# Two steps moved in a hybrid attention and mixture-of-experts layer: row tiles turned by transposing transfers, router columns in four column groups

## The chip, the cores and the metric

The kernel runs on the 8 cores of one Trainium2 chip. Each core computes half of the tokens of one of four sequences; the cores send nothing to one another. The metric is device time in microseconds of the slowest core, and smaller is better.

## What is computed

One encoder layer over x, 4 sequences of 4096 tokens with 1024 features. Cut to what matters here:

```
h = rmsnorm(x, g_attn)
q_d, k_d, v_d, q_f, k_f, v_f, f_logit = split(h @ w_in)     # 1024 -> 3080 columns
A = rmsnorm(differential_attention(rope(q_d), rope(k_d), v_d), g_diff)   # 4 heads
B = forgetting_attention(q_f, k_f, v_f, cumsum(log_sigmoid(f_logit)))    # 8 heads
x = x + concat(A, B) @ w_out
hm = rmsnorm(x, g_ffn)
router = hm @ [router_group_w, router_expert_w]             # 1024 -> 4 + 16 columns
x = x + top2_experts_in_top1_group(hm, router)              # 16 experts, silu(gate) * up, down
return rmsnorm(x, g_final)
```

## The kernel before

A core holds 2048 own tokens as queries and all 4096 tokens of its sequence as keys, in a row order of its own. Rows come in tiles of 128, four tiles are a block, and two blocks share one block of queries. Every engine's instructions are written out by hand, in order, with semaphores between the engines. SyncE issues most loads and stores, GpSimd the casts of expert weights and the gathers. The stages, with their times in the trace of core 1, are:

1. The sweep (0 to 247 us) norms all 32 row tiles, turns each (tokens on partitions become features on partitions, in `hT`), and projects keys, queries and values of the differential attention.
2. The differential attention (247 to 516 us).
3. The projections of the forgetting attention from `hT` (516 to 656 us).
4. The forgetting attention (656 to 966 us), in whose gaps TensorE does the output projection, the router and the tables of which token goes to which expert; their rest follows until 1035 us.
5. The experts and the last norm (1035 to 1402 us).

**The sweep.** `fetch(n)` on SyncE loads row tile n of x, 512 KB in f32, into one of three buffers `xt`. ScalarE's `squares(n)` sums its squares and takes the root. VectorE's `scaled(n)` writes the normed bf16 row tile to one of two buffers `hb` and raises `hb_ok`. TensorE's `turn(n)` (line 651) makes eight 128x128 transposes of it into bank 0, and VectorE's `evacuated(n)` (line 577) copies them into `hT` and raises `hT_ok`. The first four row tiles are handled one by one; from then on those of block b+1 are prepared while TensorE projects block b. A block has four slots (`tt` 0 to 3) for its keys: in each, `half_of` multiplies 128 key columns with the block's 512 tokens, `move_head` permutes a rotated head, `values` projects one row tile's values (eight products of 512 columns and eight of 8), and `turn` turns one row tile of the next block. Even blocks have four more slots for the queries of two blocks, without `values` and without `turn`. At `tt == 0` TensorE waits for the whole block's rows in `hT`. VectorE's loop has `scaled`, `turned_by` (two products of a projected half with the rope tables `ct` and `sn`) and `evacuated` for each slot. GpSimd subtracts and adds those products to `rot` (lines 645 and 646) and then issues one transfer that casts expert weights (`turn_weights`). SyncE's `fetch(n)` waits for `hb_ok` of row n-3, and `trig` loads rope tables once their buffer has been used.

**The forgetting attention.** `order_work` (line 108) is a planner that runs when the kernel is built. It has for each job a cost in us, the jobs that it needs, and for those that fill TensorE's gaps an urgency. From these it lays down the order of each engine's jobs. Among the filling jobs are `m` (columns of w_out with the router's), `x` and `back` (the router's share of the residual x), `o`, `project`, `logit`, `rank` and `tell`. For each pair of row tiles n, `turned_x` on SyncE loads x turned, in two halves `xT[h]`, each of four groups of 128 features by 256 tokens in f32. Eight `x` jobs (`route_x`, line 1611) multiply them with the 20 router columns `grw` into partitions 0 to 19 of a bank; VectorE's `keep_g` copies the 20 rows to `GT`, and `route_back` multiplies them with a 20x20 identity `idf`, so that tokens are on partitions. `keep_x` copies this to `Lall`, and `log` adds the rest.

Of the kernel before, what the change touches and what calls it, by code (L numbers as in the profile page):

```python
# [8 lines left out]
BF16 = mybir.dt.bfloat16  # L9
# [98 lines left out]
def order_work(units, steps, last_of):  # L108
# [28 lines left out]
    for p in range(16):  # L137
# [3 lines left out]
        if p % 2 == 0:  # L141
            n = p // 2
            for h in range(2):
                job("SP", ("xt", n, h), 0.5, [("x", n - 1, 4 * h + 3)] * (n >= 1))
            for k in range(8):
                job("PE", ("x", n, k), 0.48, [("x", n, k - 1)] * (k >= 1) + [("xt", n, k // 4)] * (k % 4 == 0) + [("back", n - 1)] * (n >= 1 and k == 0), 2 * n + 0.2)
            job("DVE", ("keep_g", n), 0.45, [("x", n, 7)] + [("keep_x", n - 1)] * (n >= 1))
            job("PE", ("back", n), 0.7, [("keep_g", n)], 2 * n + 0.1)
            job("DVE", ("keep_x", n), 0.25, [("back", n)])
# [96 lines left out]
def build():  # L246
# [47 lines left out]
    with ExitStack() as es:  # L294
# [21 lines left out]
        turned16 = [sem(es, "turned16_%d" % i) for i in range(4)]  # L316
# [15 lines left out]
        def turn_weights(e, k):  # L332
# [4 lines left out]
            e.dma_start(out=dst[ex * 128:(ex + 1) * 128, cols], in_=w[ex][:, cols]).then_inc(turned16[ex % 4], 16)  # L337
# [60 lines left out]
        with ExitStack() as pf:  # L398
# [14 lines left out]
            with ExitStack() as ph:  # L413
# [3 lines left out]
                with ExitStack() as sw:  # L417
# [23 lines left out]
                    hT_ok = sem(sw, "hT_ok")  # L441
                    idb_in = sem(sw, "idb_in")
# [41 lines left out]
                    with nc.Block(no_gpsimd_drain=True) as block:  # L484
                        @block.sync
                        def _(e):
                            def fetch(n):
                                if n >= 3:
# [25 lines left out]
                            for blk in range(8):  # L514
                                for n in range(4 * blk + 7, min(4 * blk + 11, 32)):
                                    fetch(n)
                                if blk + 2 < 8:
                                    trig(blk + 2)

# [49 lines left out]
                        def _(e):  # L569
                            def scaled(n):  # L570
                                e.wait_ge(rooted, n + 1)
                                e.reciprocal(out=ss[:, n:n + 1], in_=ss[:, n:n + 1]).then_inc(rs_ok, 1)
# [36 lines left out]
                            for blk in range(8):  # L609
# [6 lines left out]
                                for tt, (k, half) in enumerate(((k0, 0), (k0, 1), (k1, 0), (k1, 1))):  # L616
# [3 lines left out]
                                    if ahead:  # L620
                                        evacuated(nx + tt)
# [28 lines left out]
                        def _(e):  # L650
# [44 lines left out]
                            for blk, tt in slots:  # L695
                                heads = placed[(blk, tt)]
                                if tt == 0:
                                    e.wait_ge(hT_ok, 4 * blk + 4)
# [7 lines left out]
                                if tt < 4:  # L706
                                    if blk:
                                        values(4 * blk + tt)
                                    if blk + 1 < 8:
                                        turn(4 * blk + 4 + tt)  # L710
# [15 lines left out]
                gT = lasting[:, 160:168]  # L726
                rbb = lasting[:, 168:188]
                grw = lasting[:, 188:348].rearrange("p (c n) -> p c n", c=8)
                g3 = lasting[:, 348:588].bitcast(BF16).rearrange("p (c n) -> p c n", c=8)
# [1566 lines left out]
```

## Time and profile before

| | us |
|---|---|
| median of 3 runs | 1408.8 |
| their range | 1403.63 to 1411.68 |
| the profiled execution | 1403.5 |
| its span on the slowest core (1) | 1402.0 |
| the spans of the other cores | 1376.9 to 1397.5 |

| engine, core 1 | busy us | share of the span |
|---|---|---|
| TensorE matmul | 1166.1 | 83% |
| ScalarE | 758.7 | 54% |
| VectorE | 713.7 | 51% |
| TensorE weight load | 653.1 | 47% |
| GpSimd | 431.5 | 31% |

The span counts from the first to the last instruction of a core. An engine's busy time leaves out its waits and its issuing of transfers. A matmul's end is modelled, so consecutive matmuls overlap in the records; what one costs in a stream is read from the start of the next. "Idle before" a group of instructions is the time that its engine stood still, with the releaser, the instruction that ended the wait. The granted clock is the share of full speed that TensorE was allowed. SyncE's queue is written SPq; its durations are those of issuing a transfer, not of moving it.

### The profile page before, as it was taken

To read this page: it belongs to the slowest core of one execution; us is meant where nothing else is said; L and a number is where in the kernel's file an instruction comes from. 1 tells how busy PE (TensorE), PEld (TensorE's weight loads), DVE (VectorE), ACT (ScalarE), POOL (GpSimd) and SP (SyncE) were. 2 spreads that over 40 slices of the span, in tenths; PEclk is the share of its full clock that TensorE was granted. 3 is DMA by queue.
4 is the path that set the end of the run, shared out by engine and by line. 5 is a ranking of instruction groups with operands and counts; after the bars stand their busy time and mean duration, and the time that the engine had idled before them with its cause. 6 is when DMAs were issued, how large, how long until landed. Compare 5 with 4: busy or idle time off the path is not lost. (4 is left out here: it accounts for less than half of the span.)

```text
span 1402.0 us, 31999 instructions; the slowest of 8 cores (1376.9 to 1402.0 us)
## 1 busy us (share of the span) xinstructions
PE 1166.1 (83%) x11249; PEld 653.1 (47%) x11249; DVE 713.7 (51%) x1601; ACT 758.7 (54%) x1038; POOL 431.5 (31%) x496
## 2 busy tenths in 40 slices
PE   2599999899999999998999889988739999997300
PEld 1244444566666654444554445444324556665200
DVE  2466674365656565113546366687643333332288
ACT  1244353899999972224999899984111222221132
POOL 0234344111111111112113243444552555564210
PEclk9799999899999999999999999999859999999755
DMA  7555553565566566667677865863155889899497
GB/s 176 155 135 122 136 136 39 80 81 79 74 80 82 72 83 91 89 81 104 140 138 121 153 93 94 151 137 84 46 188 189 268 291 305 278 296 314 142 325 318
DMA packets 70591, 209.04 MB, mean 149 GB/s; under 512 B 11788, under 2 KB 12572, under 8 KB 61856
## 3 DMA queue, kind: packets, MB, share of 16 engines
q0 software_dynamic: 50816, 153.14, 53.1%
q1 hardware_dynamic: 19616, 53.80, 12.3%
q8 instruction: 98, 1.61, 0.5%
q14 instruction: 61, 0.50, 0.2%
HBM read 240.73 MB, written 84.41 MB: 232 GB/s over the span
## 5 line engine op out<-in xcount | busy, mean ns | idle before, releaser
L1286 ACT ACTIVATE s_PTf<-pair 128x1024 bf16<-128x1024 f32 (+1 forms) x288 | 268.8, 1003 | 26.1 <-PE pair L380 13.1
L361 ACT ACTIVATE s_PT<-pair 128x1024 bf16<-128x1024 f32 (+1 forms) x288 | 261.5, 1036 | 5.7 <-PE pair L380 5.2
L380 PE MATMUL pair<-s_QT,s_KT 64*128 64x256 bf16 (+1 forms) x2304 | 226.9, 273 | 22.3 <-ACT s_PTf L1286 13.4
L959 PE MATMUL bank<-s_V,s_PT 128*128 128x129 bf16 x2240 | 177.4, 222 | 6.0 <-DVE s_PT L371 6.0
L959 PEld LDWEIGHTS bank<-s_V,s_PT 128*128 128x128 bf16 x2240 | 128.1, 98 | 64.9 <-issue 64.4
L380 PEld LDWEIGHTS pair<-s_QT,s_KT 64*128 64x128 bf16 x2304 | 75.7, 94 | 121.6 <-issue 87.2
L1556 PE MATMUL bank<-s_Vp,s_PTf 128*128 128x65 bf16 x2240 | 121.2, 197 | 11.2 <-DVE s_PTf L371 5.0
L326 PE MATMUL bank<-s_Oflat,s_hT 128*128 128x512 bf16 x512 | 123.4, 386 | 4.1 <-DVE s_hT L579 4.1
L1556 PEld LDWEIGHTS bank<-s_Vp,s_PTf 128*128 128x128 bf16 x2240 | 87.2, 99 | 72.0 <-issue 71.8
L1751 ACT ACTIVATE s_sg<-pair 128x288 f32<-128x288 f32 (+7 forms) x64 | 28.2, 443 | 126.1 <-PE pair L326 95.0
L1339 DVE TENSOR_TENSOR s_Vp<-s_V,s_eb 128x1040 bf16<-128x1040 bf16 (+1 forms) x80 | 94.7, 1220 | 2.3 <-PEq L782 2.1
L337 POOL DMA_DIRECT2D wd_scratch<-wd x64 | 33.5, 523 | 183.7 <-ACT s_PT L361 69.8
L326 PE MATMUL bank<-s_wdb,s_aT 128*128 128x512 bf16 (+3 forms) x368 | 83.3, 379 | 2.3 <-DVE s_Oflat L1934 1.1
L337 POOL DMA_DIRECT2D wg_scratch<-wg x64 | 33.5, 525 | 166.1 <-ACT s_PT L361 88.6
L1756 DVE TENSOR_TENSOR s_aT<-s_sg,pair 128x288 bf16<-128x288 f32 (+7 forms) x64 | 31.7, 496 | 103.3 <-PE pair L326 83.7
L326 PEld LDWEIGHTS bank<-s_Oflat,s_hT 128*128 128x128 bf16 x512 | 50.4, 99 | 66.3 <-issue 8.2
L337 POOL DMA_DIRECT2D wu_scratch<-wu x64 | 34.5, 540 | 151.6 <-ACT s_PT L361 71.2
L371 DVE TENSOR_TENSOR s_PT<-s_PT,s_eb 128x768 bf16<-128x768 bf16 x64 | 39.2, 624 | 77.3 <-ACT s_PT L361 75.3
L371 DVE TENSOR_TENSOR s_PTf<-s_PTf,maskf_top 128x768 bf16<-128x768 bf16 x64 | 41.5, 651 | 70.4 <-ACT s_PTf L1286 70.4
L828 ACT ACTIVATE s_V<-bank 128x512 bf16<-128x512 f32 x32 | 19.2, 599 | 93.0 <-PE bank L326 93.0
L909 DVE CAST s_KT<-pair 128x512 bf16<-128x512 f32 x32 | 21.8, 690 | 88.5 <-PE pair L326 88.1
L645 POOL TENSOR_TENSOR s_rot<-s_eb 128x512 bf16<-128x512 f32 x24 | 31.1, 1296 | 108.5 <-DVE s_eb L593 92.4
(302 smaller groups left out, 1931.8 us busy)
## 6 DMA issues: line engine op xcount, KB each, us to landing
s_Oflat<-xb SPq DMA_DIRECT2D x36, 512.0 KB, 4.9
wg_scratch<-wg POOLq DMA_DIRECT2D x64, 256.0 KB, 5.3
wu_scratch<-wu POOLq DMA_DIRECT2D x64, 256.0 KB, 5.1
wd_scratch<-wd POOLq DMA_DIRECT2D x64, 256.0 KB, 5.2
s_xT<-xT SPq DMA_DIRECT2D x16, 512.0 KB, 5.9
out<-s_xgT SPq DMA_DIRECT2D x16, 512.0 KB, 9.3
hm_scratch<-s_hmb SPq DMA_DIRECT2D x16, 256.0 KB, 2.3
s_wdb<-ys_scratch POOLq DMA_DIRECT2D x4, 1024.0 KB, 23.2
```

Of the source, the lines that this page charges most:

```text
L326: last = e.matmul(out=out_ap, lhsT=l, rhs=r, start=(k == 0), stop=(k == n - 1))
L337: e.dma_start(out=dst[ex * 128:(ex + 1) * 128, cols], in_=w[ex][:, cols]).then_inc(turned16[ex % 4], 16)
L361: e.activation(out=PT[:, g % RING, :].rearrange("p (z n) -> p z n", z=2)[:, :, 0:n], in_=pairs[g % 2][:, :].rearrange("p (z n) -> p z n", ...
L371: e.tensor_tensor(out=v, in0=v, in1=mk.unsqueeze(1).broadcast_to([128, 2, n]), op=ALU.min).then_inc(s["masked"], 1)
L380: mm = e.matmul(out=banks[2 * (g % 2) + z][:, k * 256:(k + 1) * 256 - q0], lhsT=KT[64 * z:64 * z + 64, kb // 8, st["d"], (kb % 8) * 128:(k ...
L645: e.tensor_tensor(out=rot[k % 2][0][:], in0=tAc, in1=tBs, op=ALU.subtract).then_inc(roped, 1)
L959: mm = e.matmul(out=banks[4 + 2 * (u % 2) + z][:, q * 129:(q + 1) * 129], lhsT=PT[:, g % RING, at0:at0 + 128], rhs=V[:, st["kb"] + k, st[" ...
L1286: e.activation(out=PT[:, g % RINGF, :].rearrange("p (z n) -> p z n", z=2)[:, :, 0:n], in_=pairs[g % 2][:, :].rearrange("p (z n) -> p z n", ...
L1339: e.tensor_tensor(out=Vp[u % 2][:, k0:k1, :].rearrange("p n (z w) -> p n z w", z=2), in0=V[:, k0:k1, d, :].rearrange("p n (z w) -> p n z w ...
L1556: mm = e.matmul(out=banks[4 + u % 2][:, o0:o0 + 65], lhsT=PT[:, g % RINGF, at0:at0 + 128], rhs=Vp[u % 2][:, st["kb"] + k, z * 65:(z + 1) * ...
L1751: e.activation(out=sg[gq % 2][:, 0:n], in_=banks[0 if gq % 2 == 0 else 2][:, 0:n], func=AF.Silu).then_inc(s["silued"], 1)
L1756: e.tensor_tensor(out=aT[b2][:, ft, 0:n], in0=sg[gq % 2][:, 0:n], in1=banks[1 if gq % 2 == 0 else 3][:, 0:n], op=ALU.mult).then_inc(s["act ...
```

## The change

In the sweep, row tiles from the fifth on are no longer turned by TensorE and copied by VectorE. SyncE issues eight transposing transfers for each, from `hb` to `hT`, each of 128 rows by 128 bf16 columns, in the order of its queue ahead of the fetch that waits for the same row. Two semaphores `hT_in`, for even and odd row tiles, count them. VectorE's `scaled(n)` waits until the transfers of row n-2 have landed, since they read the same `hb`, and TensorE waits at the start of each block after the first until all its rows have.

In the forgetting attention, a pair of row tiles has two `x` jobs in place of eight. Each job has four products, one for each group of features, with the router's columns padded with zeros to 32, into partitions 0 to 31, 32 to 63, 64 to 95 and 96 to 127 of the bank. `GT` takes all 128 partitions, and the identity, four times one above another, adds the four groups up in `route_back`. The planner's costs say 0.55 us a job in place of 0.48.

Small things go with it: the buffers `rwl`, `gT`, `rbb`, `grw` and `g3` lie elsewhere in `lasting`, with one clearing of `grw`; `idf` is the first constant loaded and counted with `xT`; two semaphores in place of four count the weights' casts.

```diff
@@ -141,10 +141,10 @@
             for h in range(2):
-                job("SP", ("xt", n, h), 0.5, [("x", n - 1, 4 * h + 3)] * (n >= 1))
-            for k in range(8):
-                job("PE", ("x", n, k), 0.48, [("x", n, k - 1)] * (k >= 1) + [("xt", n, k // 4)] * (k % 4 == 0) + [("back", n - 1)] * (n >= 1 and k == 0), 2 * n + 0.2)
-            job("DVE", ("keep_g", n), 0.45, [("x", n, 7)] + [("keep_x", n - 1)] * (n >= 1))
+                job("SP", ("xt", n, h), 0.5, [("x", n - 1, h)] * (n >= 1))
+            for h in range(2):
+                job("PE", ("x", n, h), 0.55, [("x", n, h - 1)] * h + [("xt", n, h)] + [("back", n - 1)] * (n >= 1 and h == 0), 2 * n + 0.2)
+            job("DVE", ("keep_g", n), 0.45, [("x", n, 1)] + [("keep_x", n - 1)] * (n >= 1))
             job("PE", ("back", n), 0.7, [("keep_g", n)], 2 * n + 0.1)
@@ -439,6 +439,7 @@
+                    hT_in = [sem(sw, "hT_in%d" % i) for i in range(2)]
@@ -484,8 +485,18 @@
                         def _(e):
+                            def turn_rows(n):
+                                e.wait_ge(hb_ok, n + 1)
+                                if n >= 6:
+                                    e.wait_ge(hT_in[n % 2], 128 * ((n - 4) // 2))
+                                for c in range(8):
+                                    e.dma_start(out=hT[:, c, n * 128:(n + 1) * 128], in_=hb[n % 2][:, c * 128:(c + 1) * 128],
+                                                transpose=True).then_inc(hT_in[n % 2], 16)
+
                             def fetch(n):
-                                if n >= 3:
+                                if n >= 7:
+                                    turn_rows(n - 3)
+                                elif n >= 3:
                                     e.wait_ge(hb_ok, n - 2)
@@ -516,6 +527,8 @@
                                     trig(blk + 2)
+                            for n in range(29, 32):
+                                turn_rows(n)
 
@@ -569,6 +582,8 @@
                                 e.wait_ge(rooted, n + 1)
+                                if n >= 6:
+                                    e.wait_ge(hT_in[n % 2], 128 * ((n - 4) // 2))
                                 e.reciprocal(out=ss[:, n:n + 1], in_=ss[:, n:n + 1]).then_inc(rs_ok, 1)
@@ -617,8 +632,6 @@
                                     turned_by(k, half)
-                                    if ahead:
-                                        evacuated(nx + tt)
                                 if blk % 2 == 0:
@@ -694,8 +707,9 @@
                                 heads = placed[(blk, tt)]
-                                if tt == 0:
-                                    e.wait_ge(hT_ok, 4 * blk + 4)
+                                if tt == 0 and blk:
+                                    for i in range(2):
+                                        e.wait_ge(hT_in[i], 256 * blk)
                                 if (blk, tt) == (0, 4):
@@ -706,8 +720,6 @@
                                         values(4 * blk + tt)
-                                    if blk + 1 < 8:
-                                        turn(4 * blk + 4 + tt)
                                 if len(heads) > 1:
@@ -723,10 +735,10 @@
                 rwl = lasting[:, 0:160].rearrange("p (c n) -> p c n", c=8)
-                gT = lasting[:, 160:168]
-                rbb = lasting[:, 168:188]
-                grw = lasting[:, 188:348].rearrange("p (c n) -> p c n", c=8)
-                g3 = lasting[:, 348:588].bitcast(BF16).rearrange("p (c n) -> p c n", c=8)
+                gT = lasting[:, 640:648]
+                rbb = lasting[:, 648:668]
+                grw = lasting[:, 240:496].rearrange("p (c n) -> p c n", c=8)
+                g3 = lasting[:, 0:240].bitcast(BF16).rearrange("p (c n) -> p c n", c=8)
 
@@ -940,7 +952,8 @@
                             step(e.tensor_tensor(out=temp[:], in0=rwl, in1=gT.unsqueeze(2).broadcast_to([128, 8, 20]), op=ALU.mult))
-                            step(e.tensor_copy(out=grw, in_=temp[:]))
+                            step(e.memset(grw, 0.0))
+                            step(e.tensor_copy(out=grw[:, :, 0:20], in_=temp[:]))
                             three_parts(e, step, g3, temp[:])
@@ -1197,6 +1210,7 @@
 
+                            e.dma_start(out=idf[:], in_=identf_d).then_inc(xT_in[0], 16)
                             for job in order["SP"]:
@@ -1208,7 +1222,6 @@
                                 if job[0:3] == ("xt", 0, 1):
-                                    e.dma_start(out=idf[:], in_=identf_d).then_inc(const_in, 16)
                                     e.dma_start(out=gbf[:], in_=g_ffn.broadcast_to([128, 1024])).then_inc(const_in, 16)
@@ -1226,7 +1239,7 @@
                                 if p == 0:
-                                    e.wait_ge(const_in, 16 * 8)
+                                    e.wait_ge(const_in, 16 * 7)
                                 e.wait_ge(rooted, p + 1)
@@ -1379,7 +1392,7 @@
                                 e.wait_ge(x_done, 3 * n + 2)
-                                e.tensor_copy(out=GT[n % 2][0:20, :], in_=bank[0:20, 0:256]).then_inc(x_kept, 1)
+                                e.tensor_copy(out=GT[n % 2][:], in_=bank[:, 0:256]).then_inc(x_kept, 1)
 
@@ -1435,7 +1448,7 @@
                                     if m == 0:
-                                        e.wait_ge(const_in, 16 * 8)
+                                        e.wait_ge(const_in, 16 * 7)
                                     e.wait_ge(ranked, m + 1)
@@ -1608,19 +1621,17 @@
 
-                            def route_x(n, c, bank):
-                                if c % 4 == 0:
-                                    e.wait_ge(xT_in[c // 4], 16 * (n + 1))
-                                mm = e.matmul(out=bank[0:20, 0:256], lhsT=grw[:, c, :], rhs=xT[c // 4][:, c % 4, :], start=(c == 0), stop=(c == 7))
-                                if c % 4 == 3:
-                                    mm.then_inc(x_done, 1)
+                            def route_x(n, h, bank):
+                                e.wait_ge(xT_in[h], 16 * (n + 1 if h else n + 2))
+                                for j in range(4):
+                                    mm = e.matmul(out=bank[32 * j:32 * j + 32, 0:256], lhsT=grw[:, 4 * h + j, :], rhs=xT[h][:, j, :],
+                                                  start=(h == 0), stop=(h == 1))
+                                mm.then_inc(x_done, 1)
 
                             def route_back(n, bank):
-                                if n == 0:
-                                    e.wait_ge(const_in, 16 * 8)
                                 e.wait_ge(x_kept, 2 * n + 1)
                                 for q in range(2):
-                                    mm = e.matmul(out=bank[:, 256 + 20 * q:276 + 20 * q], lhsT=GT[n % 2][0:20, 128 * q:128 * q + 128], rhs=idf[0:20, :],
+                                    mm = e.matmul(out=bank[:, 256 + 20 * q:276 + 20 * q], lhsT=GT[n % 2][:, 128 * q:128 * q + 128], rhs=idf[:],
                                                   start=True, stop=True, skip_group_check=True)
@@ -2239,7 +2250,7 @@
         "perm": _perm(),
-        "identf": np.eye(128, 20, dtype=f32),
+        "identf": np.tile(np.eye(32, 20, dtype=f32), (4, 1)),
         "identb": np.eye(128, dtype=f32).astype(ml_dtypes.bfloat16),
 ...
         "rk": _ranking(),

```

## Rows read from the trace of the kernel before

**Rows 1.** The cores: span and mean granted TensorE clock.
```profile
core 1: 1402.0 us, clock 0.934
```

**Rows 2.** Windows, core 1: length, busy PE, PEld, DVE, ACT, POOL, PEclk, DMA share, GB/s.
```profile
98.00:148.00 50.00, 46.06 (x314) 23.79 (x315) 32.17 (x51) 21.98 (x45) 21.19 (x19) 1.00 0.59 142
...
656.00:966.00 310.00, 279.90 (x3896) 148.00 (x3897) 191.19 (x322) 281.17 (x326) 101.76 (x116) 0.97 0.72 128
966.00:1035.00 69.00, 42.37 (x311) 22.68 (x307) 44.40 (x119) 13.71 (x32) 38.77 (x28) 0.79 0.21 72
```

**Rows 3.** Timeline of PE, blocks 2 and 3: start, us, instruction, count, idle before, releaser.
```profile
98.38 1.89 PE L326 MATMUL pair<-s_hT,s_wK 128*128 128x512 bf16 x8 [1.19 <-DVE s_hT L579]
...
102.47 0.61 PE L657 MATMUL pair<-s_identb,s_hb 128*128 128x128 bf16 x8
102.91 0.59 PE L326 MATMUL pair<-s_rot,s_zt 128*128 128x512 bf16 x2
...
117.39 1.89 PE L326 MATMUL pair<-s_hT,s_Oflat 128*128 128x512 bf16 x8
...
125.59 1.89 PE L326 MATMUL pair<-s_hT,s_wK 128*128 128x512 bf16 x8
...
147.75 1.89 PE L326 MATMUL pair<-s_hT,s_wK 128*128 128x512 bf16 x8 [1.19 <-DVE s_hT L579]
```

**Rows 4.** Waits of PE, 98 to 148 us: us in total, times, longest.
```profile
PE pair L326 <- DVE s_hT L579: 2.4, 2, 1.2
PE pair L657 <- DVE s_hb L574: 2.4, 5, 1.1
```

**Rows 5.** Timeline of SyncE's queue: a fetch of the sweep, then two constants.
```profile
96.40 0.33 SPq L490 DMA_DIRECT2D s_Oflat<-xb  x1
...
659.00 0.76 SPq L1213 DMA_DIRECT2D s_tri<-ustrict  x1
659.80 0.73 SPq L1214 DMA_DIRECT2D s_tri<-onesb  x1
```

**Rows 6.** Timeline of SyncE's queue at the start of the kernel.
```profile
9.26 3.50 SPq L509 DMA_DIRECT2D s_tri<-tri  x1
12.80 1.42 SPq L510 DMA_DIRECT2D s_onesf<-onesf  x1
```

**Rows 7.** The page, part 6: a transfer's count, KB each, us to landing.
```profile
hm_scratch<-s_hmb SPq DMA_DIRECT2D x16, 256.0 KB, 2.3
```

**Rows 8.** Timeline of DVE: the first row normed in block 3.
```profile
128.63 1.28 DVE L574 SCALAR_TENSOR_TENSOR s_hb<-s_Oflat,s_ss 128x1024 bf16<-128x1024 f32 x1
```

**Rows 9.** Waits of all engines, 56 to 256 us: the products wait for GpSimd.
```profile
DVE s_eb L592 <- POOL s_rot L646: 37.2, 19, 3.4
```

**Rows 10.** Timeline of PE after the last exponential.
```profile
975.26 2.77 PE L1614 MATMUL bank<-s_xT,lasting_top 128*20 128x256 f32 x12
...
991.49 3.63 PE L1614 MATMUL pair<-s_xT,lasting_top 128*20 128x256 f32 x16
...
1002.62 3.57 PE L1598 MATMUL bank<-s_wo,s_OTt 128*128 128x512 bf16 x8 [0.16 <-DVE s_OTt L1363]
```

**Rows 11.** Timeline of PE in the forgetting attention, one x job among scores and values.
```profile
695.08 0.61 PE L1614 MATMUL bank<-s_xT,lasting_top 128*20 128x256 f32 x2
695.62 0.39 PE L380 MATMUL pair<-s_QT,s_KT 64*128 64x256 bf16 x4
695.95 0.42 PE L1556 MATMUL bank<-s_Vp,s_PTf 128*128 128x65 bf16 x8
```

**Rows 12.** Waits of ACT, 656 to 966 us: us in total, times, longest.
```profile
ACT s_PTf L1286 <- PE pair L380: 13.1, 19, 4.0
ACT s_PTf L1286 <- PE bank L1556: 10.4, 6, 3.6
```

**Rows 13.** SyncE's DMA queue, packets, MB, share: 656 to 690 us, then 0 to 320.
```profile
q1 hardware_dynamic: 1587, 2.26, 24.6%
...
q1 hardware_dynamic: 8352, 22.55, 23.5%
```

## What the change is expected to do, put down before it was run

> **What bounds the kernel now.** I read the spans of the cores first: the slowest sets the time, and its profiled execution lasts 1402.0 us from first to last instruction and 1403.5 us in all [rows 1]; the median of the three runs is 1408.8, 5.3 above. All sums are made against 1403.5, and 5.3 is added at the end. Next I read the windows by stage. In the two that the change touches, the sweep (a pair of blocks, 98 to 148 us) and the second attention (656 to 1035 us), TensorE is busy 46 of 50 us and 280 of 310 us, so both are near its pace [rows 2]. No later stage waits for a clock or for a transfer that was started at a set time, so what a stage gains or loses reaches the end.
>
> The order of TensorE's work in one pair of sweep blocks shows where the sweep's time goes. The even block starts at 98.38, its queries at 117.39, the odd block at 125.59, the next even block at 147.75: 27.2 and 22.2 us, 49.4 a pair [rows 3]. In a pair TensorE turns eight row tiles, each holding it 0.44 us (102.47 to 102.91), 3.5 us together. Its waits for the normed rows and for their copy add 2.4 + 2.4 us in 50 [rows 4], of which two waits of 1.2 stand at the starts of two even blocks, so 3.6 a pair. Without turns and waits a pair is 49.4 - 3.5 - 3.6 = 42.3 us: 24.5 even, 17.4 odd.
>
> **Part one: what leaves.** From the second block on, 28 row tiles lose 8 transposes and one VectorE copy each. VectorE's copy hides under TensorE's work. TensorE would win up to 7.1 us a pair, some 25 us over the sweep, if nothing new were late.
>
> **Part one: what comes.** SyncE issues 8 transposing transfers a row tile, 224 in all, ahead of the fetch of x that shares its queue. Queued behind SyncE's wait and these issues are that fetch and, at each block's end, the rope tables. VectorE's `scaled(n)` now waits until row n-2 has landed. Behind it on VectorE stand the products of `turned_by`; for them wait GpSimd's rotation and, two jobs later, TensorE's bank. Above all TensorE's `tt == 0` of a block waits until the last of its four rows has landed. Before an odd block the queries (8.2 us) cover that; before an even block there is no cover.
>
> No row of before shows a transposing transfer, so I bound its price by SyncE's plain ones. On an idle queue one costs 0.33 us of SyncE [rows 5]. Two transfers of just this shape, 128 rows of 256 B, cost 0.76 and 0.73 us where they stand one behind another [rows 5]. With the queue backed up at the start two plain ones cost 3.50 and 1.42 us [rows 6]. I take 0.76: same bytes, same rows, a burst. A short transfer lands 2.3 us after its issue at best [rows 7]; I take that for the landing.
>
> The sum for an even block: a row costs SyncE 8 x 0.76 + 0.33 for the fetch + 0.2 for waits = 6.6 us, against 4.4 us of TensorE's work for it. The first row is already being issued when the block starts, so the last has landed at 4 x 6.6 + 0.6 = 27.0 us. That is no change (27.2). For an odd block: VectorE normed the first row 4.3 us after the block's start (128.63 + 1.28, against 125.59) [rows 3, 8], as it had the queries' products to do and waits for GpSimd there (37.2 us of such waits in 200 [rows 9]); without the turns those come about 2.3 us earlier, so 2.0. Then 2.0 + 26.4 + 2.3 = 30.7 us against 22.2: 8.5 us worse. Three odd blocks are followed by another block: +26 us. The last block has no rows ahead and stays as it is, and so does the first, whose own rows TensorE still turns.
>
> A longer odd block leaves TensorE idle for 30.7 - 17.4 = 13 us. After idle time its clock is low: the same eight 128x512 matmuls take 1.89 us in the sweep and 3.57 us after a wait in the end of the second attention, where the mean granted clock is 0.79 [rows 2, 3, 10]. One such group costs 1.7 us; I take 2.5 for each restart, some 8 us for three. **Part one: +34 us.** It decides by the price of a transfer: with 0.66 us the two parts cancel.
>
> **Part two: the router's x columns.** Before, each of 8 pairs of row tiles has 8 jobs, each a f32 product with 20 stationary columns that is recorded as two matmuls and holds TensorE 0.54 us (695.08 to 695.62) [rows 11]: 64 x 0.54 = 34.6 us. After, two jobs of four products each, in four groups of 32 columns. If the four run side by side a job costs about what one product does, 16 x 0.54 = 8.6 us: 26 us less. If they run one after another nothing is won: the bounds are 0 and -26. That TensorE can overlap partial matmuls the scores show: four of 64 rows by 256 columns take 0.33 us to the next instruction, under the 0.43 us that 1024 columns need at 2.4 GHz [rows 11]. How much of 26 us lies on the path: ScalarE's exponentials run almost without gaps and lost 13.1 + 10.4 us to TensorE in the 310 us to 966 [rows 12]. Then TensorE alone sets the pace until 1002, with x jobs among it: 6 jobs at 975.26 (12 records) take 2.8 us, 8 at 991.49 (16 records) 3.6 [rows 10]; with 8 more between 958 and 968, 44 records in all, it is 10 us; three quarters go, 7.5. Of the 23.5 us before that I count a fifth, 4.5, since the jobs stand in gaps that the exponentials leave. The planner (`order_work`) also orders the rest anew, which I can't cost and hold in the bounds. **Part two: -12 us**, between 0 and -22. The zeroing of `grw`, the larger evacuation into `GT` (the same 256 columns) and the constants' new order are single instructions beside others: nothing. The weights' semaphores, two for four, change no wait: nothing.
>
> **Forecast.** 1403.5 + 34 - 12 = 1425.5; as a median 1431. Its own range is 1410 to 1465.
>
> **The rivals.** (1) *Quick transfers*, on the other side: SyncE issues each in 0.33 us. A row then costs it 3.2 us, TensorE stays the bound in even blocks, 2.7 us better in each of four, and an odd block ends with the last row's landing, VectorE's norm at about 16.4 + 2.6 + 2.3 = 21.3 against 22.2. Sweep -13, with part two -25: 1384. For it: SyncE's fetches in the sweep do cost 0.33. Against it: eight in a row are a burst, and bursts in the trace are dearer [rows 5, 6]. (2) *Backed-up transfers*: each holds SyncE 1.42 us, as the plain one behind a full queue did [rows 6]. A row costs 11.9 us; even blocks 48.2 (+21.0, four), odd ones 47.6 (+25.4, three), together +160, restarts of the clock in seven blocks +17, part two -12: 1574. For it: DMA engines are already 0.59 busy in the sweep [rows 2]. Against it: the backed-up rows are from the start, with a 1 MB load beside them. The Trainium skill's "VectorE: DVE Perf Modes", section "The three transpose paths", gives 1309 ns for a 128x128 bf16 tile by the DMA crossbar against 390 on TensorE, and no row here shows whether such times add up in one queue. By that figure, if they add up, the time would be 1549 (11.0 us a row, even blocks +17.4, odd ones +21.8). The skill's "Advanced Engine Details and Errata", "X-Bar Transpose (TRN2)", says that transposing DMAs are as fast as regular ones, which would leave the sum at the price of a plain burst. (3) *The DMA engines become the bound.* From 656 to 690 us SyncE's queue moved 1587 packets, 1232 of them short, in 24.6% of 16 engines' 34 us, 134 us. At 0.144 us for a large packet (the mean of the first 320 us: 8352 packets in 23.5%) a short one took 0.067 us [rows 13]. A row tile of 1024 such packets is 4.3 us of 16 engines, eight are 34 us a pair, on top of 0.59 x 49.4 = 29: 63 against 49.4. Over 3.5 pairs +49, with restarts and part two: 1453. (4) *Near the crossing*: 0.6 to 0.7 us a transfer, parts cancel, 1402 to 1416. (5) *The column groups don't overlap*: part two is 0 and each case 12 us later; about one in six, within each case's range.
>
> **How the numbers follow.** Chances: the forecast 0.37, quick 0.22, backed-up 0.22, DMA engines 0.10, near the crossing 0.09. The range must take in both outer cases, for without either one more than 2 in 10 is left out: 1383 to 1590. A measurement of this kernel can tell 0.5%, 7 us, from no change. Faster by more: 0.22, the quick case. Within: 0.09. Slower by more: 0.69.
>
> **What would show it.** In the profile after: SyncE's issue times of the transposing transfers at 0.7 to 0.8 us each, and 6 to 7 us a row; waits of TensorE on a DMA into `hT`, at each even block's start and about 13 us long; the sweep ending some 34 us later; x jobs at some 0.5 to 0.6 us a job of four products, and about 25 us less TensorE time in the second attention. The forecast is wrong if a transfer costs SyncE 0.5 us or less (the odd block then stays near 22 to 24 us), if one costs over 1 us (even blocks grow too), or if the stage between the last exponential and the gathers isn't shorter.

## The result, and the profile after

The changed kernel takes 1551.8 us (median of 4 runs, 1548.7 to 1570.2) against 1408.8. The ratio measured over the executions is 1.105, with a 95% interval of 1.097 to 1.113; the two medians alone give 1.102. The prediction said slower, by 1.6%; it is 10.5%. Executions of e1 and of some others on this chip were disturbed, mostly in the experts, the profiled ones of e1, e2, e7 and e9 among them; where no ratio is given below (e1, e3, e4, e8), the lengths of the stages carry the reading.

Stage lengths in us, mean of the eight cores, in each kernel's profiled execution (the sweep ends with the first exponential of the differential attention; "attention" is from the first exponential of the forgetting attention to the last, "rest" from there to the experts' first turned tile):

| kernel | sweep | attention | rest | both | experts |
|---|---|---|---|---|---|
| before | 242.8 | 308.3 | 73.1 | 381.4 | 355.3 |
| after | 384.8 | 322.7 | 65.1 | 387.8 | 362.0 |
| e1, part one alone | 384.1 | 307.7 | 73.0 | 380.7 | 366.8 |
| e2, part two alone | 239.9 | 318.0 | 65.3 | 383.2 | 368.1 |
| e3, plain copies | 288.9 | 307.3 | 73.1 | 380.4 | 356.0 |
| e4, two transfers a row tile | 247.8 | 305.9 | 72.6 | 378.5 | 358.1 |
| e5, one transfer a row tile | 252.8 | 308.4 | 72.8 | 381.2 | 356.6 |
| e8, e5 without tiles 4 to 7 | 245.0 | 306.6 | 74.0 | 380.6 | 356.9 |
| e7, e8 without 11, 19, 27 | 234.3 | 308.1 | 73.9 | 382.0 | 363.1 |
| e6, e2 with later x jobs | 243.2 | 311.3 | 66.0 | 377.3 | 352.8 |
| e10, e2 in the old order | 242.3 | 306.6 | 74.1 | 380.7 | 357.0 |
| e9, e7 with e6 | 234.0 | 314.5 | 66.2 | 380.6 | 360.7 |
| e11, e7 with e10 | 236.2 | 305.6 | 75.0 | 380.6 | 355.6 |

Each row is one execution. Unchanged sweeps lie at 240 to 243, and the two middle stages together, where no edit touches them, at 378.5 to 382.0, so differences of some 3 us are noise. The differential attention (267) and the projections (144) are the same in all, within 1 us. The experts, which no kernel here touches, scatter by more than part two is worth.

The slowest core after, in the profiled execution (before: [rows 1]), and then SyncE's DMA queue on the page (packets, MB, share), which answers to [rows 13]. Its packets fill 13.5% of the time of 16 engines:

```profile
core 5: 1568.6 us, clock 0.884
```

```profile
q1 hardware_dynamic: 55456, 61.16, 13.5%
```

The window of the sweep (columns as in [rows 2]): TensorE is busy 147 of 290 us, at 0.76 of its clock; the DMA engines are less busy than before (0.47 against 0.59).

```profile
60.00:350.00 290.00, 146.79 (x782) 64.41 (x782) 91.75 (x137) 68.97 (x138) 61.44 (x60) 0.76 0.47 100
```

The line of the transposing transfers (count, then shortest, median and longest issue in ns), who waited for them, and the timeline of SyncE's queue. This answers to [rows 5, 6]:

```profile
L493 SPq DMA_TRANSPOSE s_hT<-s_hb x224: 1083/1202/2654, 47.2 to 354.0; - x112
...
  PE pair L326: 137.4, 7
  DVE s_ss L587: 87.5, 15
...
DMA to landing us min/median/max: 2.3/2.6/10.8
```

```profile
58.61 9.82 SPq L493 DMA_TRANSPOSE s_hT<-s_hb  x8
68.48 0.57 SPq L501 DMA_DIRECT2D s_Oflat<-xb  x1
69.20 9.80 SPq L493 DMA_TRANSPOSE s_hT<-s_hb  x8
79.05 0.56 SPq L501 DMA_DIRECT2D s_Oflat<-xb  x1
79.76 9.79 SPq L493 DMA_TRANSPOSE s_hT<-s_hb  x8
```

SyncE issues without a gap: 10.6 us a row tile. TensorE's block starts (answering to [rows 3]) come every 44.4 us, odd and even alike, four times 10.6 and the rope tables:

```profile
90.92 3.47 PE L326 MATMUL pair<-s_hT,s_wK 128*128 128x512 bf16 x8 [14.58 <-DMA s_hT<-s_hb]
135.33 3.46 PE L326 MATMUL pair<-s_hT,s_wK 128*128 128x512 bf16 x8 [25.90 <-DMA s_hT<-s_hb]
...
224.37 3.31 PE L326 MATMUL pair<-s_hT,s_wK 128*128 128x512 bf16 x8 [26.29 <-DMA s_hT<-s_hb]
268.52 3.42 PE L326 MATMUL pair<-s_hT,s_wK 128*128 128x512 bf16 x8 [15.00 <-DMA s_hT<-s_hb]
```

On the mean of the cores the first block takes 48.2 us in place of 28.7, the three odd ones before another block 45.1 in place of 22.0, and the even ones after the first 44.5 in place of 27.2. The last block, without rows ahead, is 2 us longer.

In the forgetting attention of core 1, the four products of an x job take 0.57 us to the next instruction, where one took 0.54 [rows 11]; but one of the jobs starts after a wait for its load:

```profile
807.32 0.64 PE L1627 MATMUL bank<-s_xT,lasting_top 128*32 128x256 f32 x8 [0.93 <-DMA s_xT<-xT]
807.89 0.39 PE L380 MATMUL pair<-s_QT,s_KT 64*128 64x256 bf16 x4
...
823.69 1.08 PE L1627 MATMUL bank<-s_xT,lasting_top 128*32 128x256 f32 x8 [10.49 <-DMA s_xT<-xT]
```

TensorE stands 10.5 us, and ScalarE's next exponential comes after 11.2 us of idle time. In all, ScalarE's waits for scores rise from 13.1 us [rows 12] to 35.3, while those for `bank`, the other 10.4 us of [rows 12], fall to 1.4:

```profile
ACT s_PTf L1299 <- PE pair L380: 35.3, 26, 11.2
```

### The profile page after: what moved, and what is told of

It is laid out like the page before. It is cut to its first block and busy times, and to the rows that moved or that the text cites. A ratio compares the mean times of both kernels' runs of the same rounds, so it can differ in the third digit from the quotient of the medians.

```text
span 1568.6 us, 31723 instructions; the slowest of 8 cores (1525.9 to 1568.6 us)
## 1 busy us (share of the span) xinstructions
PE 1153.0 (74%) x11025; PEld 639.2 (41%) x11025; DVE 699.4 (45%) x1574; ACT 760.2 (48%) x1038; POOL 423.6 (27%) x496
## 3 DMA queue, kind: packets, MB, share of 16 engines
q1 hardware_dynamic: 55456, 61.16, 13.5%
## 5 line engine op out<-in xcount | busy, mean ns | idle before, releaser
L380 PE MATMUL pair<-s_QT,s_KT 64*128 64x256 bf16 (+1 forms) x2304 | 230.8, 277 | 28.5 <-ACT s_PTf L1299 21.2
L326 PE MATMUL pair<-s_hT,s_wK 128*128 128x512 bf16 x128 | 41.2, 482 | 137.4 <-DMA s_hT<-s_hb 137.4
L1569 PE MATMUL bank<-s_Vp,s_PTf 128*128 128x65 bf16 x2240 | 125.8, 200 | 11.2 <-issue 6.2
L550 ACT ACTIVATE s_KT<-pair 128x512 bf16<-128x512 f32 x32 | 19.1, 597 | 174.6 <-PE pair L326 174.3
L326 PEld LDWEIGHTS pair<-s_hT,s_wK 128*128 128x128 bf16 x128 | 13.8, 115 | 158.9 <-issue 151.6
L326 PEld LDWEIGHTS bank<-s_Oflat,s_hT 128*128 128x128 bf16 x512 | 50.7, 100 | 67.5 <-issue 10.4
L337 POOL DMA_DIRECT2D wu_scratch<-wu x64 | 34.5, 540 | 158.5 <-ACT s_PT L361 71.2
```

Of the source, the lines that this page charges most:

```text
L326: last = e.matmul(out=out_ap, lhsT=l, rhs=r, start=(k == 0), stop=(k == n - 1))
L380: mm = e.matmul(out=banks[2 * (g % 2) + z][:, k * 256:(k + 1) * 256 - q0], lhsT=KT[64 * z:64 * z + 64, kb // 8, st["d"], (kb % 8) * 128:(k ...
L1569: mm = e.matmul(out=banks[4 + u % 2][:, o0:o0 + 65], lhsT=PT[:, g % RINGF, at0:at0 + 128], rhs=Vp[u % 2][:, st["kb"] + k, z * 65:(z + 1) * ...
```

## Experiments: which part lost the time

**e1** is the sweep's part alone: `order_work`, `route_x`, `keep_g` and `grw` are as before. e3, e4, e5, e7 and e8 below are e1 with an edit of their own. Against the change:

```diff
-            for h in range(2):
-                job("PE", ("x", n, h), 0.55, ...
+            for k in range(8):
+                job("PE", ("x", n, k), 0.48, ...
```

> Part one alone; the forgetting attention is that of before. Theory A: the loss is SyncE's price of about 1.2 us for each of 224 transposing transfers, and part two lost another 7 us on its own; then the sweep ends about 140 us later than before (first exponential of the differential attention at about 385 us) and the time is about 1545 us, ratio 1.096. Rival B: part two won the 12 us of the forecast and the sweep costs more than its own stage shows; then this kernel is slower than the whole change, about 1564 us, ratio 1.11.

The sweep takes 384.1 us, as in the whole change (384.8), and the rest is that of before (380.7). The fastest execution took 1544.1 us, beside 1398.3 for the fastest of the kernel before. By the stages theory A holds: part one is the whole loss.

**e2** is the second part alone; the sweep is that of before, so that `turn` and `evacuated` are back and the waits for `hT_in` gone. Against the change, cut to its first lines:

```diff
-                                if n >= 7:
-                                    turn_rows(n - 3)
-                                elif n >= 3:
+                                if n >= 3:
                                     e.wait_ge(hb_ok, n - 2)
```

> Part two alone; the sweep is that of before. Theory A: the products in column groups save TensorE its 25 us, but TensorE waits on the second pair's load of turned x for some 10 us and the exponentials wait with it; from the first exponential of the forgetting attention to the experts' first turn it takes 388 us in place of 380, and the time is about 1416 us (ratio 1.005). Rival B (the forecast's term): about 368 us for the stage and 1397 us (ratio 0.991).

The ratio is 1.003 (0.997 to 1.008): no change that can be told, and not the 12 us of the forecast. Attention 318.0 us in place of 308.3, the rest 65.3 in place of 73.1: together 383.2, between the two theories' numbers but nearer A. TensorE waited 8 to 12 us for the loads of turned x on every core.

## Experiments: what a transposing transfer costs

**e3** copies in place of turning, so `hT` holds normed rows that are not turned and the values computed from them are others; the bytes and the instructions' number stay.

```diff
-                                    e.dma_start(out=hT[:, c, ...], in_=hb[n % 2][...],
-                                                transpose=True).then_inc(hT_in[n % 2], 16)
+                                    e.dma_start(out=hT[:, c, ...], in_=hb[n % 2][...]).then_inc(hT_in[n % 2], 16)
```

> As e1, but each of the 224 transfers is a plain copy of the same 128 rows of 256 B to the same place, so that hT holds rows that are not turned and all that follows is computed from these; only the sweep is read. Theory A: turning itself is dear; a plain transfer costs SyncE 0.35 to 0.8 us, a row tile 3 to 7 us in place of 10.6, and the sweep ends between 240 and 285 us. Rival B: any burst of eight on this queue is dear; 1.2 us each again, the sweep ends near 385 us.

```profile
L493 SPq DMA_DIRECT2D s_hT<-s_hb x224: 464/586/2269, 49.4 to 271.6; - x112
```

A plain transfer of the same shape costs SyncE 0.59 us in the same place. So turning doubles SyncE's price. Plain transfers are dearer than 0.33 us here too, but not because they are eight: the first of a row takes 0.46 us, the other seven 0.60, and the single fetch straight behind them 0.59, where one after a pause took 0.33 [rows 5]. The sweep takes 288.9 us, just beyond theory A's 285 and far from rival B's 385. That is more than my formula gives for 0.59 us. What it left out shows on VectorE after a block has started (core 1, block at 101.63):

```profile
110.32 0.16 DVE L586 RECIPROCAL s_ss<-s_ss 128x1 f32<-128x1 f32 x1 [3.59 <-ACT s_ss L541]
...
121.18 0.16 DVE L586 RECIPROCAL s_ss<-s_ss 128x1 f32<-128x1 f32 x1 [3.04 <-DMA s_hT<-s_hb]
```

The norm of the second row tile of the next block waits for ScalarE, which first does work of the block's own first slot, and that of the fourth for the landing of the second's transfers. SyncE stands idle meanwhile, although it is nearly the bound.

**e5** asks whether the price is one of the instruction or of the bytes, and **e4** puts a point between, with two transfers of 512 columns. First e5's edit, then e4's:

```diff
-                                for c in range(8):
-                                    e.dma_start(out=hT[:, c, n * 128:(n + 1) * 128], in_=hb[n % 2][:, c * 128:(c + 1) * 128],
-                                                transpose=True).then_inc(hT_in[n % 2], 16)
+                                e.dma_start(out=hT[:, :, n * 128:(n + 1) * 128], in_=hb[n % 2][:],
+                                            transpose=True).then_inc(hT_in[n % 2], 16)
```

```diff
-                                for c in range(8):
-                                    e.dma_start(out=hT[:, c, n * 128:(n + 1) * 128], in_=hb[n % 2][:, c * 128:(c + 1) * 128],
+                                for c in range(2):
+                                    e.dma_start(out=hT[:, 4 * c:4 * c + 4, n * 128:(n + 1) * 128], in_=hb[n % 2][:, c * 512:(c + 1) * 512],
                                                 transpose=True).then_inc(hT_in[n % 2], 16)
```

> As e1, but one transposing transfer of 128 rows by 1024 columns for each row tile in place of eight of 128 columns: 28 in all, same bytes, same waits. Theory A: the price is one of the instruction; a row tile costs SyncE 1.2 to 2.5 us, the sweep no longer waits on it and ends at or before the old 247 us, time about 1396 us (ratio 0.99). Rival B: the price goes with the bytes or with the 16-row pieces; a row tile costs 9.6 us again, time about 1545 us (ratio 1.096).

> As e5, but two transposing transfers of 128 rows by 512 columns for each row tile. Theory A: SyncE's price is one of the instruction, 1.2 us at any of the three widths, so 2.5 us a row tile, and the sweep ends within 5 us of that of e5 (253 us, mean of the cores). Rival B: the price has a part by width, and 512 columns cost under 1.0 us.

First the line of e5 on core 2, then that of e4 on core 1:

```profile
L492 SPq DMA_TRANSPOSE s_hT<-s_hb x28: 1232/1233/20342, 49.1 to 229.6; - x28
```

```profile
L493 SPq DMA_TRANSPOSE s_hT<-s_hb x56: 1175/1232/6223, 48.6 to 225.3; - x56
```

As medians of a core that is 1.20 to 1.23 us for 128 columns, 1.23 to 1.27 for 512 and 1.22 to 1.23 for 1024: the price is the instruction's. With one transfer a row tile the sweep falls from 384 to 252.8 us. Still it doesn't win: ratio 1.010 (1.004 to 1.016), 10 us behind the old sweep, not the 13 ahead that I expected. Two causes offer themselves. TensorE waits three times some 7.8 us for `hT` at the starts of the even blocks (core 0):

```profile
146.84 3.57 PE L326 MATMUL pair<-s_hT,s_wK 128*128 128x512 bf16 x8 [7.88 <-DMA s_hT<-s_hb]
```

And in the first block the longest transfer takes SyncE 5.5 to 20.3 us, on each of the eight cores; on core 2 it is that of row tile 6, issued 3.3 us after GpSimd's 1 MB load of `wQ`:

```profile
52.23 0.53 POOL L652 DMA_DIRECT2D s_Oflat<-wsw  x1 [32.85 <-DVE s_hb L588]
...
55.51 20.34 SPq L492 DMA_TRANSPOSE s_hT<-s_hb  x1
```

The load is late as well: it lands 26.0 us after its issue on core 2 (11 to 26 us on the eight cores), against 8.6 to 13.0 in e8 below. TensorE waits for it in the first block, longest on core 6:

```profile
PE pair L326 <- DMA s_Oflat<-wsw: 23.1, 1, 23.1
```

The first block takes 34.5 us on the mean of the cores, against 28.7 before. In e4, whose longest transfer beside the same load is 3.9 to 6.4 us, it takes 27.7; of those of 128 columns in e1 none beside it took more than 1.8 us. So the collision grows with the width of the transfer.

**e8** and **e7** take these away one after the other. `by_sync` says which row tiles go by transfer. Against e5, cut:

```diff
+                    def by_sync(n):
+                        return n >= 8                      # e8
+                        return n >= 8 and n % 8 != 3       # e7
...
+                                    if blk + 1 < 8 and not by_sync(4 * blk + 4 + tt):
+                                        turn(4 * blk + 4 + tt)
```

> As e5, but row tiles 4 to 7 are turned by TensorE; from tile 8 on all by one transfer each. Theory A: the two causes of e5's loss are apart: no transfer over 10 us is left (none beside the load of wQ), the first block costs what it did, and TensorE still waits about 7 us on hT before each of three even blocks; the sweep ends 3 to 8 us before that of e5 (245 to 250 us, mean of the cores). Rival B: a transfer's long issue comes from any other load, and some of over 10 us remain at other places; the sweep ends at 253 us as in e5.

> As e5 (one transposing transfer a row tile), but row tiles 4 to 7 and the last one before each even block (11, 19, 27) are turned by TensorE as before: 21 transfers. Theory A: what e5 loses in the sweep are the transfers beside GpSimd's 1 MB load of wQ (up to 20 us for one) and the uncovered landing before even blocks (7 us each); with both gone the sweep ends 5 to 12 us before that of the kernel before (230 to 238 us, mean of the cores, against 243), ratio 0.994. Rival B: the loads of x behind the transfers, or VectorE's and GpSimd's loop, take over, and the sweep ends at 243 us as before, ratio 1.000.

In e8 no transfer takes SyncE over 2.6 us on any core, the first block is back at 28.6 us, and the sweep is 8 us shorter than in e5 (245.0); TensorE still waits 20 to 22 us in three waits on each core. In e7 those are gone (at most 2.1 us, on some cores none), and the sweep takes 234.3: 8.5 us less than before. (The three kernels with this sweep, e7, e9 and e11, have 234.0 to 236.2, the four with the old one 239.9 to 243.2: 7 us on the mean.) Theory A holds for both causes. The collision with the load of `wQ` is shown by its going with the transfers of that block; how the two hold each other up is not shown. The whole kernel is at 0.999 (0.995 to 1.003): 8.5 us in 1409 is 0.6%, of which this measurement shows nothing.

## Experiments: why part two gains nothing

**e6** lets the planner reckon with the load.

```diff
-                ready[n] = max(done[a] + (20.0 if a[0] in ("wot", "wo") else ...
+                ready[n] = max(done[a] + (20.0 if a[0] in ("wot", "wo") or a[0] == "xt" and a[1] <= 1 else ...
```

> As e2 (part two alone), but the planner reckons 20 us in place of 6 from SyncE's issue to the landing of the first two pairs of turned x, as the trace shows for the second, so that TensorE's second pair of x jobs is placed later. Theory A: the wait of 7 to 10 us of TensorE on that load was all that made part two lose; it goes, and the forgetting attention up to the experts takes about 9 us less than in e2: 373 to 376 us, against 381 before; time 1402 us, ratio 0.995. Rival B: ScalarE sets the pace of the exponentials, so that TensorE's freed time only lets it stand idle longer, and what moves out of the end stretches the attention; the wait goes but the stage stays at 380 us or more, ratio 1.000.

TensorE's waits on turned x fall to 0 to 4.4 us, and the two stages to 377.3 us, 5.9 less than in e2, about the size of the wait. But e9 below has the same order and takes 380.6, so of these 6 us only some 3 are seen twice. Against before it is 4 us at most, in place of 25 us of removed work, and the ratio is 0.998 (0.994 to 1.003). ScalarE still waits 16 to 22 us for scores, no less than before. The planner moves other work into TensorE's free time: all x jobs now come before the last exponential, and of the 320 matmuls of `w_out` 83 come after it in place of 96. So the attention grows by 3 us (311.3) where the rest loses 7 (66.0).

**e10** keeps the old order, so that TensorE's time is freed and nothing else moves.

```diff
-                            def route_x(n, h, bank):
+                            def route_x(n, c, bank):
+                                if c % 4 != 3:
+                                    return
+                                h = c // 4
```

> Part two alone, but with the planner of before, so that every engine keeps its old order: the fourth and the eighth x job of a pair do the four products each, the six others do nothing. TensorE has 25 us less to do and nothing else moves. Theory A: the freed time is worth something only where TensorE alone sets the pace, the 10 us of x jobs after 958 us of which three quarters go; the forgetting attention up to the experts takes 372 to 376 us against 381, time 1401 us, ratio 0.995. Rival B: the stage is held by ScalarE and by VectorE's chain up to the tables, and stays at 380 us, ratio 1.000. Rival C: all of the 25 us is on the path, 358 us, ratio 0.983.

Rival B holds: attention 306.6, rest 74.1, ratio 0.999 (0.994 to 1.004). Among the exponentials TensorE was busy 267 us on core 0 where it had been busy 279, at a granted clock of 0.94 where it had been 0.96, and ScalarE's waits stayed at 24 us. In the rest, what I had counted as path closes up again. First before, then e10, both core 1, from the end of the projections:

```profile
982.19 5.30 PE L1598 MATMUL pair<-s_wo,s_OTt 128*128 128x512 bf16 x16 [2.61 <-DVE s_OTt L1363]
...
996.60 0.61 PE L1649 MATMUL bank<-s_QT 128*128 128x128 bf16 x8 [1.48 <-DVE s_QT L1462]
```

```profile
967.24 0.59 PE L1625 MATMUL bank<-s_idf,s_GT 128*128 128x20 f32 x4 [1.49 <-DVE s_GT L1383]
969.56 6.54 PE L1599 MATMUL pair<-s_wo,s_OTt 128*128 128x512 bf16 x16 [1.73 <-DVE s_OTt L1364]
...
980.10 1.07 PE L1618 MATMUL pair<-s_xT,lasting_top 128*32 128x256 f32 x16
985.67 0.97 PE L1651 MATMUL bank<-s_QT 128*128 128x128 bf16 x8 [4.50 <-DVE s_QT L1463]
```

The last eight x jobs take 1.1 us in place of 3.6 [rows 10], and TensorE then waits 4.5 us for VectorE's tables where it waited 1.5. The 16 matmuls before take 6.5 us in place of 5.3, at a granted clock of 0.54 in place of 0.66 (columns as in [rows 2]; again first before, then e10). In e10 TensorE had stood idle twice just ahead of them (1.49 and 1.73 us), in the kernel before once (2.61):

```profile
982.00:987.00 5.00, 4.81 (x15) 1.93 (x16) 3.95 (x11) 0.00 (x0) 2.49 (x3) 0.66 0.44 134
```

```profile
970.00:976.00 6.00, 6.00 (x19) 2.19 (x18) 3.10 (x10) 0.00 (x0) 3.27 (x3) 0.54 0.34 100
```

VectorE's chain up to the tables ends last there: from TensorE's counting products (L1633 at 987.55 before, L1635 at 976.16 in e10) to the matmuls on the table that VectorE makes from them it is 9.0 us before and 9.5 in e10. The x jobs had filled that wait.

**e9** and **e11** join e7's sweep with e6 and with e10. The first lines of their sweep, against the change (the transfer is one of 1024 columns, as in e5):

```diff
                                 e.wait_ge(hb_ok, n + 1)
-                                if n >= 6:
-                                    e.wait_ge(hT_in[n % 2], 128 * ((n - 4) // 2))
+                                if not by_sync(n):
+                                    return
+                                if landed(n - 2, n % 2):
+                                    e.wait_ge(hT_in[n % 2], 16 * landed(n - 2, n % 2))
```

> The sweep of e7 with the forgetting attention of e6. Theory A: both gains add up, since they lie in different stages: 8 + 6 us, time about 1395 us, ratio 0.989. Rival B: neither stage gains and the ratio is 1.000.

> The sweep of e7 (21 row tiles by one transfer each, the others by TensorE) with the second part of e10 (column groups in the old order). Theory A: sweep 8 us and forgetting attention 6 us shorter than before on the mean of the cores, time about 1395 us, ratio 0.990. Rival B: the order is without effect and the ratio is that of e9, 0.998.

e9 is at 0.998 (0.994 to 1.002), e11 at 0.997 (0.991 to 1.002). Their sweeps are 8.8 and 6.6 us shorter than that of before, their second stages the same to 1 us. So only the sweep's half of theory A came; e9's other 6 us and e11's did not. They are far from the change's 1.105, and no version here is shown to beat the kernel before.

## Why the prediction was wrong

- **What bounds the kernel** was read rightly for the sweep: freed of the turns where something covers the landing, it is 8.5 us shorter (e7), less than the bound of 25.
- **The price of a transfer** is the term of the sum that failed: "I take 0.76: same bytes, same rows, a burst". It is 1.20 us. The nearest rows were plain transfers, and turning doubles the price (0.59 against 1.20 in the same place). With 1.20, and the fetch and the gaps as measured, the formula of the second rival gives 8 x 1.20 + 0.57 + 0.4 = 10.6 us a row tile, 43.0 us an even block (+15.8, four) and 42.4 an odd one (+20.2, three): 124, with 2.5 us for each of seven restarts 141. The sweep lost 142. The mechanism (SyncE's issue time, then the landing, then the block's start) was right, but not where it bites: even blocks, which I had held unchanged, grew by 17 us each, the three odd ones by 23 in place of 8.5, and the first block, which was to stay as it is, by 19.5, since SyncE turns the second block's rows in it.
- **The crossing at 0.66 us** was wrong as well: e3, at 0.59, still loses 46 us. The formula holds where SyncE issues without a gap; near the crossing it needs the waits of the second and the fourth norm.
- **The rivals.** Backed-up transfers, at 0.22, came nearest (1574 by a price of 1.42), though its reason was not the right one: a transfer costs 1.23 us also when there is one a row tile (e5), so the price is no backlog of the eight. The DMA engines as the bound is refuted by their busy share, 0.47 in the sweep. The Trainium skill's "VectorE: DVE Perf Modes", "The three transpose paths", has 1309 ns a tile, and by it I had written 1549; the trace agrees with the figure (1.20 us a transfer of one tile) and shows that such times do add up in one queue. But e5 shows that it is a price of the instruction, as 1024 columns cost 1.23. That figure deserved more weight than the two plain constants. The Trainium skill's "Advanced Engine Details and Errata", "X-Bar Transpose (TRN2)", has transposing DMAs as fast as regular ones; for SyncE's issue the runs show 1.20 against 0.59, while the times from issue to landing are alike (medians of 2.5 to 2.9 us in the change, 2.7 to 3.1 in e3).
- **Part two.** That four products run side by side was right: 0.57 us a job. The step that failed is "three quarters go, 7.5", and with it the 4.5 us among the exponentials: e10 takes the same jobs out and gains nothing. I had taken TensorE's dense timeline after 966 us for the path, without asking what VectorE still had to do. In the change itself the rest did get 8 us shorter, as the prediction asked, but all x jobs had moved among the exponentials, and those took 14 us longer. What I had said can't be costed, the new order, took 3 to 6 us by a wait on a load (e2 against e9 and e6). And TensorE's busy time in the two stages fell by 18 us on the mean of the cores, not by the 25 foreseen.
- **The chances**: slower by over 0.5% had 0.69, and that is what came; the time lies inside the stated range of 1383 to 1590, but six times as far from before as the likeliest value. That the range held it is luck: its upper end came from a case whose reason is not what happened.

## What to carry to other kernels

Before moving work to a queue, count instructions and not bytes: with many small transfers the issuing engine was the resource here, and the row of a plain transfer was no measure of a transposing one. Put as much into one instruction as its form allows, look for large loads beside it, and move only what has other work between its landing and its use. Work taken from an engine that looks full is worth nothing while another engine's chain, here VectorE's tables and ScalarE's exponentials, ends last.

## What was not expected of the hardware

- A transposing transfer costs SyncE 1.2 us whether it turns 128, 512 or 1024 columns of 128 rows; it lands some 2.6 us after its issue (128 columns) or 5 (1024).
- Beside a 1 MB casting load of GpSimd a transposing transfer of 1024 columns held SyncE for up to 20.3 us, one of 512 for up to 6.4, one of 128 for up to 2.3 (in the change), and the load itself took up to 26.0 us to land; beside the 256 KB casts of the later sweep none of e8 took more than 2.6 us.
- A plain transfer costs SyncE more straight behind another: a fetch of 512 KB takes 0.33 us after a pause [rows 5] and 0.59 behind the copies of e3, and such a copy of 128 rows of 256 B 0.46 after a pause and 0.60 behind another.
